# Attention in a two-layer encoder: bias subtracted on the way out of PSUM, score products of both halves side by side, denominators from a column of ones

**Profiler page.** One profiled execution on the slowest core, in us unless ns is written; L12 is line 12 of the kernel. 1 busy time (PEld: TensorE's weight loads), 2 busy tenths in 40 slices (PEclk: granted clock), 3 DMA queues, 4 the chain that ended last, 5 costly groups with the idle time before them and its releaser, 6 DMA issues.

```text
span 3391.4 us, 54958 instructions; the slowest of 8 cores (3371.2 to 3391.4 us)
## 1 busy us (share of the span) xinstructions
PE 3085.2 (91%) x22054; PEld 1831.1 (54%) x22054; DVE 1158.1 (34%) x2470; ACT 671.8 (20%) x1587; POOL 271.2 (8%) x391
## 2 busy tenths in 40 slices
PE   1299995797999999999999889989899999999997
PEld 0055552444555555555555445556566666666664
DVE  0543334424142213141222636652414414141417
ACT  1222223323000000000001546641300000000013
POOL 0000001001000000000000122410100000000000
PEclk9599996898999999999999999999899999999999
DMA  9956764244777877777752231214343444444443
GB/s 194 191 110 133 140 130 94 86 75 75 125 125 127 142 127 127 125 125 125 127 95 52 41 73 36 57 26 75 53 74 68 81 75 75 75 73 73 72 73 113
DMA packets 78139, 327.71 MB, mean 97 GB/s; under 512 B 19825, under 2 KB 39153, under 8 KB 43697
## 3 DMA queue, kind: packets, MB, share of 16 engines
q0 software_dynamic: 40432, 283.66, 47.7%
q1 hardware_dynamic: 37458, 40.54, 4.1%
HBM read 593.07 MB, written 10.19 MB: 178 GB/s over the span
## 4 chain that ended last, share of the span: by engine, by line
PE 85%; DVE 5%; DMA 3%; ACT 3%; issue 2%; SPq 2%; another core or an unknown queue 1%; POOL 0%; DVEq 0%; ACTq 0%; POOLq 0%
PE ps L308 85%; SPq L303 2%; DVE X L314 1%; DVE SCR L314 1%; ACT HB L311 1%; DMA X<-xT 1%; DVE X L317 1%; ACT SCR L311 1%; DVE SCR L681 1%; DMA RING<-wgu 1%; DMA UBraw<-UBraw 1%; POOL HB L693 0%; DMA kT_o<-UBraw 0%; DMA RING<-wpw 0%
## 5 line engine op out<-in xcount | busy, mean ns | idle before, releaser
L308 PE MATMUL ps<-HB,RING 128*128 128x384 bf16 (+2 forms) x11712 | 1946.0, 327 | 81.9 <-DVE X L317 20.7
L308 PEld LDWEIGHTS ps<-HB,RING 128*128 128x128 bf16 x11712 | 1140.4, 99 | 852.8 <-issue 159.5
L308 PE MATMUL ps<-UBraw,RING 128*128 128x384 bf16 (+3 forms) x5248 | 814.0, 313 | 1.8 <-DVE AMB L317 0.8
L308 PEld LDWEIGHTS ps<-UBraw,RING 128*128 128x128 bf16 x5248 | 492.7, 98 | 301.6 <-issue 19.2
L317 DVE SCALAR_TENSOR_TENSOR X<-ps,MOD,X 128x16 f32<-128x16 f32 (+2 forms) x1120 | 454.9, 447 | 469.9 <-PE ps L308 466.8
L314 DVE TENSOR_TENSOR UBraw<-ps,SCR 128x384 bf16<-128x384 f32 (+2 forms) x264 | 144.2, 547 | 1184.0 <-PE ps L308 1177.8
L311 ACT ACTIVATE SCR<-ps 128x416 f32<-128x416 f32 (+4 forms) x336 | 169.0, 504 | 1782.0 <-PE ps L308 1759.8
L311 ACT ACTIVATE SCR<-X 128x384 bf16<-128x384 f32 (+3 forms) x224 | 135.9, 609 | 260.0 <-DVE X L317 257.3
L308 PE MATMUL ps<-SCR,ONESB 128*128 128x384 bf16 (+3 forms) x336 | 87.7, 357 | 76.9 <-ACT SCR L311 73.1
L127 POOL DMA_DIRECT2D RING<-wgu x88 | 46.8, 531 | 1169.5 <-PE ps L308 1169.4
L311 ACT ACTIVATE SCR<-ps,UBraw 128x193 bf16<-128x193 f32 (+1 forms) x264 | 109.1, 419 | 90.7 <-DVE UBraw L1263 41.5
(11 more groups left out here) (91 smaller groups left out, 1058.9 us busy)
## 6 DMA issues: line engine op xcount, KB each, us to landing
RING<-wmod POOLq DMA_DIRECT2D x96, 1024.0 KB, 15.4
RING<-wgu POOLq DMA_DIRECT2D x88, 1024.0 KB, 8.9
RING<-wdn POOLq DMA_DIRECT2D x40, 1024.0 KB, 8.6
RING<-wpw POOLq DMA_DIRECT2D x24, 1024.0 KB, 15.4
RING<-wqkv POOLq DMA_DIRECT2D x10, 1024.0 KB, 9.0
X<-xT SPq DMA_DIRECT2D x4, 2368.0 KB, 55.2
RING<-wo POOLq DMA_DIRECT2D x8, 1024.0 KB, 8.8
X<-xT SPq DMA_DIRECT2D x8, 768.0 KB, 4.4
```

The lines of the kernel that those rows point to most:

```text
L308: return PE.emit(nc.tensor.matmul(out, lhsT=lhsT, rhs=rhs, start=start, stop=stop, **kw))
```

**Starting point.**

| what | value |
|---|---|
| median of 3 runs | 3391.57 us (3391.39 to 3393.15) |
| profiled execution, its own time | 3392.49 us |
| profiled execution, span of the slowest core | 3391.4 us (all cores 3371.2 to 3391.4) |
| TensorE (PE) busy, whole span | 3085.2 us, 91% |
| VectorE (DVE) busy | 1158.1 us, 34% |
| ScalarE (ACT) busy | 671.8 us, 20% |
| GpSimd (POOL) busy | 271.2 us, 8% |
| granted TensorE clock, mean over the slowest core | 0.961 of full speed |
| attention steps | first product with V at 1998.3 us, last at 2256.8 us |

**Computes.**

```python
def sink_attention(q, k, v, bias, valid, sinks):
    s = jnp.einsum('bnqhgd,bnkhd->bnhgqk', q, k,
                   preferred_element_type=jnp.float32) * (HEAD_DIM ** -0.5)
    s = s + bias
    if valid is not None:
        s = jnp.where(valid, s, -jnp.inf)
    sink = jnp.broadcast_to(sinks.astype(jnp.float32).reshape(N_KV_HEADS, GROUP, 1, 1),
                            s.shape[:-1] + (1,))
    p = jax.nn.softmax(jnp.concatenate([s, sink], axis=-1), axis=-1)[..., :-1]
    return jnp.einsum('bnhgqk,bnkhd->bnqhgd', p.astype(v.dtype), v)
```

**Change tried.** The host negates nothing in the bias table; instead the query projection comes out with scale -0.125, so PSUM holds minus the scores. VectorE subtracts the f32 bias from it into a new tile SS in SBUF (one for each half, used again in every step), takes the row minimum of that, and ScalarE computes exp(minimum - SS) with scale -1. The bias products, their high and low tiles and the GpSimd work that built them are gone; the mask is still a product, in the first step of a block. The four score products of a step are issued together, alternating between the two halves. V gets a column of ones after each head's 64 channels, so the product with V also gives the sum of the probabilities; the sink's exponential is copied by GpSimd and added. The copy of the turned output goes from VectorE to ScalarE, the copy of the transposes of half 1 goes to ScalarE in every third step, and the order inside a step is new.

```diff
-        VS = SLOT3[:, 2 * NKT:2 * NKT + 1024].rearrange("p (s w c) -> p s w c", w=2, c=256)
+        VS = SLOT3[:, 2 * NKT:2 * NKT + 1040].rearrange("p (s w g c) -> p s w g c", w=2, g=4, c=65)
         PB = carve(SCR, 0, (128, 2, 2, 514), BF16)
-        BH = carve(SCR, 4112, (128, 8, 386), BF16)
-        VT = carve(SCR, 10304, (128, 9, 256), BF16)
-        PT = carve(SCR, 14912, (128, 2, 512), BF16)
-        STG = carve(UBraw, 33792, (128, 2, 386), F32)
+        SS = carve(SCR, 4112, (128, 2, 386), F32)
+        VT = carve(SCR, 10304, (128, 9, 260), BF16).rearrange("p i (g c) -> p i g c", c=65)
+        PT = carve(SCR, 15104, (128, 2, 512), BF16)
+        STG = [carve(UBraw, 33792, (128, 2, 386), F32), carve(SCR, 7200, (128, 2, 386), F32)]
         MROW = carve(UBraw, 36880, (128, 386), BF16)
         NM = carve(UBraw, 37664, (128, 16), F32)
         DEN = carve(UBraw, 37728, (128, 16), F32)
+        ESK = carve(UBraw, 37792, (128, 16), F32)
...
-        ts2(MASK[:], FLAG[:], -1.0, 1e30, ALU.add, ALU.mult)
-        DVE.emit(nc.vector.tensor_scalar_mul(out=BQ8[:], in0=VTs[:, VO["bq"]:VO["bq"] + 16], scalar1=0.125))
+        ts2(MASK[:], FLAG[:], -1.0, -1e30, ALU.add, ALU.mult)
+        DVE.emit(nc.vector.tensor_scalar_mul(out=BQ8[:], in0=VTs[:, VO["bq"]:VO["bq"] + 16], scalar1=-0.125))
...
+        POOL.emit(nc.gpsimd.memset(SLOT3[:, 2 * NKT:2 * NKT + 1040], 1.0))
+        POOL.wait(POOL.tick())
         for s in range(2):
             dma(POOL, KT[:, :, 1152 + 144 * s:1280 + 144 * s], ckT[s], ld[9])
-            t_cache = dma(POOL, VS[:, s, 0, :], cv[s], ld[9])
+            t_cache = dma(POOL, VS[:, s, 0, :, 0:64], cv[s].rearrange("p (g c) -> p g c", c=64), ld[9])
...
-                DVE.emit(nc.vector.tensor_copy(out=VT[:, i, :], in_=PS[bi][:, 0:256]))
+                DVE.emit(nc.vector.tensor_copy(out=VT[:, i, :, 0:64], in_=PS[bi][:, 0:256].rearrange("p (g c) -> p g c", c=64)))
...
-        stg_sem = newsem("stg")
-        stg_t, build_tok, smm_last = {}, {}, {}
+        stg_sem = [newsem(f"stg{i}") for i in range(2)]
+        stg_t, ttr_last = {}, {}
 
         def load_stg(q):
             if q < len(bsq):
-                SP.wait(build_tok.get(q - 1))
-                stg_t[q] = dma(SP, STG, biasA[q], stg_sem)
-
-        def build(q):
-            if q < len(bsq):
-                hi, lo = [BH[:, 4 * (q % 2) + k:4 * (q % 2) + 4:2, :] for k in range(2)]
-                POOL.wait(stg_t[q], smm_last.get(q - 2))
-                POOL.emit(nc.gpsimd.tensor_copy(out=hi, in_=STG))
-                POOL.wait(POOL.tick())
-                POOL.emit(nc.gpsimd.tensor_tensor(out=lo, in0=STG, in1=hi, op=ALU.subtract))
-                build_tok[q] = POOL.tick()
+                SP.wait(ttr_last.get(q - 2))
+                stg_t[q] = dma(SP, STG[q % 2], biasA[q], stg_sem[q % 2])
...
-                            scale=0.125, bias=BQ8[:, n:n + 1])
+                            scale=-0.125, bias=BQ8[:, n:n + 1])
...
+        DVE.wait(t_kv, t_cache)
+        DVE.emit(nc.vector.memset(VT, 1.0))
+        sync(DVE)
         for i in range(11):
             v_turn(i)
         t_v = DVE.tick()
         SP.wait(t_kv, t_v, *kv_t)
-        POOL.wait(t_kv, t_v, *kv_t)
-        DVE.wait(*kv_t)
+        DVE.wait(t_v, *kv_t)
         load_stg(0)
-        build(0)
         load_stg(1)
-        build(1)
-        load_stg(2)
         DVE.emit(nc.vector.memset(PB, 0.0))
         DVE.emit(nc.vector.memset(MROW, 0.0))
+
+        for bi in (2, 3):
+            DVE.emit(nc.vector.memset(PS[bi][:, 0:386], 0.0))
         sync(DVE)
-        for o, n in ((1, 128), (193, 64)):
+        for o, n in ((0, 128), (192, 64)):
...
+        smm_tok, ssb_tok, max_tok, exp_tok, esk_tok, tr_tok, pt_tok, pv_tok, on_tok, ot_tok = ({} for _ in range(10))
+
+        def span(s):
+
+            return ((0, 193), 193) if steps[s][0] == "p" else ((0, 241), 145)
+
+        def s_mm(s):
+
             kind, x, i, q = steps[s]
-            bank = PS[2 + h]
-            bank_wait(2 + h)
-            PE.wait(q_tok[x] if kind == "p" else q_tok[4 * x + 3], build_tok[q])
+            PE.wait(q_tok[x] if kind == "p" else q_tok[4 * x + 3])
             mask = kind == "p" and i == 0
-            hp = slice(64 * h, 64 * h + 64)
-            for k in range(2):
-                mm(bank[:, 0:386], IDB[:], BH[:, 4 * (q % 2) + 2 * h + k, :], k == 0, False)
-            if mask:
-                mm(bank[:, 0:386], ONESB[0:1, :], MROW[0:1, :], False, False)
+            lo, nk = span(s)
+            for h in range(2):
+                bank_wait(2 + h)
+                if mask:
+                    mm(PS[2 + h][:, 1:385], ONESB[0:1, :], MROW[0:1, 0:384], True, False)
             for j in range(2):
-                if kind == "p":
-                    mm(bank[:, 1 + 192 * j:193 + 192 * j], QT[hp, 2048 * x + 128 * (2 * i + j):2048 * x + 128 * (2 * i + j) + 128],
-                       KT[hp, x // 4, 64 * (2 * i + j):64 * (2 * i + j) + 192], False, j == 1, tile_position=(64 * h, 0))
-                else:
-                    mm(bank[:, 1 + 193 * j:145 + 193 * j], QT[hp, 16384 + 256 * x + 128 * j:16384 + 256 * x + 128 * j + 128],
-                       KT[hp, x, 1152 + 144 * j:1296 + 144 * j], False, j == 1, tile_position=(64 * h, 0))
-            smm_tok[(s, h)] = PE.tick()
-            smm_last[q] = PE.tick()
+                for h in range(2):
+                    hp = slice(64 * h, 64 * h + 64)
+                    o = lo[j] + 1 - j
+                    if kind == "p":
+                        lhsT = QT[hp, 2048 * x + 128 * (2 * i + j):2048 * x + 128 * (2 * i + j) + 128]
+                        rhs = KT[hp, x // 4, 64 * (2 * i + j):64 * (2 * i + j) + 192]
+                    else:
+                        lhsT = QT[hp, 16384 + 256 * x + 128 * j:16384 + 256 * x + 128 * j + 128]
+                        rhs = KT[hp, x, 1152 + 144 * j:1296 + 144 * j]
+                    mm(PS[2 + h][:, o:o + nk - 1], lhsT, rhs, not mask, not mask or j == 1, tile_position=(64 * h, 0))
+            smm_tok[s] = PE.tick()
+
+        def s_bias(s, h):
+            q = steps[s][3]
+            DVE.wait(smm_tok[s], stg_t[q], exp_tok.get((s - 1, h)))
+            tt(SS[:, h, :], PS[2 + h][:, 0:386], STG[q % 2][:, h, :], ALU.subtract)
+            bank_tok[2 + h] = [DVE.tick()]
+            ssb_tok[(s, h)] = DVE.tick()
+            ttr_last[q] = DVE.tick()
 
         def s_max(s, h):
-            nk = 193 if steps[s][0] == "p" else 145
-            o = 4 * (s % 4) + 2 * h
-            DVE.wait(smm_tok[(s, h)], exp_tok.get((s - 4, h)))
-            DVE.emit(nc.vector.tensor_reduce(out=NM[:, o:o + 2], in_=PS[2 + h][:, 0:386].rearrange("p (j k) -> p j k", j=2)[:, :, 0:nk],
-                                             axis=mybir.AxisListType.X, op=ALU.max, negate=True))
+            DVE.wait(ssb_tok[(s, h)], exp_tok.get((s - 4, h)))
+            lo, nk = span(s)
+            m = 4 * (s % 4) + 2 * h
+            if steps[s][0] == "p":
+                DVE.emit(nc.vector.tensor_reduce(out=NM[:, m:m + 2], in_=SS[:, h, :].rearrange("p (j k) -> p j k", j=2),
+                                                 axis=mybir.AxisListType.X, op=ALU.min))
+            else:
+                for j in range(2):
+                    DVE.emit(nc.vector.tensor_reduce(out=NM[:, m + j:m + j + 1], in_=SS[:, h, lo[j]:lo[j] + nk],
+                                                     axis=mybir.AxisListType.X, op=ALU.min))
             max_tok[(s, h)] = DVE.tick()
 
         def s_exp(s, h):
-            nk = 193 if steps[s][0] == "p" else 145
-            ACT.wait(max_tok[(s, h)], tr_tok.get((s - 2, h)), on_tok.get(s - 4))
+            lo, nk = span(s)
+            ACT.wait(max_tok[(s, h)], tr_tok.get((s - 2, h)), esk_tok.get(s - 2))
             for j in range(2):
-                po = (0, 257 + 64)[j]
-                o = 4 * (s % 4)
-                act(PB[:, s % 2, h, po:po + nk], PS[2 + h][:, 193 * j:193 * j + nk], AF.Exp, bias=NM[:, o + 2 * h + j:o + 2 * h + j + 1],
-                    accum_out=DEN[:, o + 2 * j + h:o + 2 * j + h + 1])
-            bank_tok[2 + h] = [ACT.tick()]
+                po = (0, 321)[j]
+                m = 4 * (s % 4) + 2 * h + j
+                act(PB[:, s % 2, h, po:po + nk], SS[:, h, lo[j]:lo[j] + nk], AF.Exp, scale=-1.0, bias=NM[:, m:m + 1])
             exp_tok[(s, h)] = ACT.tick()
 
-        def s_rec(s):
-            d = DEN[:, 4 * (s % 4):4 * (s % 4) + 4]
-            DVE.wait(exp_tok[(s, 0)], exp_tok[(s, 1)])
-            DVE.emit(nc.vector.reciprocal(out=d, in_=d))
-            rec_tok[s] = DVE.tick()
+        def s_sink(s):
+
+            e = 321 + span(s)[1] - 1
+            POOL.wait(exp_tok[(s, 0)], exp_tok[(s, 1)], on_tok.get(s - 4))
+            POOL.emit(nc.gpsimd.tensor_copy(out=ESK[:, 4 * (s % 4):4 * (s % 4) + 4].rearrange("p (j h) -> p h j", h=2),
+                                           in_=PB[:, s % 2, :, 0:e + 1:e]))
+            esk_tok[s] = POOL.tick()
 
         def t_mm(s):
```

(87 more changed lines are left out.)

**Estimate beforehand.** TensorE was taken as the limit of filled attention steps, then the single buffer SS; 54 steps gaining 0.4 us give 22 us, unfilled steps nothing, memsets and vanished bias build about cancel: 3369 us, range 3354 to 3384.

**Outcome.** Run time stayed within half a per cent, down by 0.34%.

The kernel after took 3381.06 us (median of 14 runs), beside 3392.19 us for the kernel before (14 runs). The ratio is 0.9966 (95% interval 0.9957 to 0.9975), a gain of about 11.5 us where 22.6 us were forecast. Executions in which the cores of one die ran at a lower clock (three of the 14 after, one of the 14 before) are left out of this ratio and of every median and spread that follows; without them the two medians are 3379.24 and 3391.80 us. The profiled pair lies 15 us apart: 3392.49 us before, 3377.6 us after.

What follows compares the result with a forecast made beforehand.

Steps and rivals of the forecast that it cites:

- The direction: Whole kernel: faster at 0.87, same 0.08, slower 0.05, with TensorE the limit while projection products fill the attention's gaps.
- Some 54 filled steps gain 0.4 us, 22 us together: Attention steps with projection products in their gaps: each shortens by 0.4 us, 22 us in all.
- The 4.17 us: Length of an attention step before the change, from 94 reductions of prompt steps in 200 us, one sample step 48 steps.
- the 3.75 us: Filled step after the change: the loop through single buffer SS, reductions, exponentials, copy, a projection eviction and handovers, about 3.75 us.
- The mechanism given for the 3.75 us: Single buffer SS sets the step: half 1's subtraction waits for half 1's exponentials of the step before.
- about 3.2 was said: TensorE's need per attention step after the bias products go: about 3.2 us.
- 2.55 becomes about 3.2 us: VectorE's work per attention step: two subtractions of about 0.55 us each added, less the copy given to ScalarE.
- about 3.2 us were forecast too: ScalarE's work per attention step: from 2.70 to about 3.2 us, with copies gained and accumulator reads lost.
- The unfilled steps: The last ten or so attention steps, without filler: no gain, since they were never bound by products.
- The way to the other side: SS loop, two added self-waits in the normalisation and ScalarE's slower queue: 4.4 us a step, about 3405 us; slower 0.05.

**Why the prediction was wrong.**

The time of 3381 us lies inside the range that I gave, 3354 to 3384, but the gain is half of the 22.6 us that were forecast.

**The direction was right, and so was its cause.** I said that TensorE is the limit of the filled steps and that the vanished bias products free about 1 us of it a step. Measured: from the first score product to the next other product there are now 0.27 us for all four, where two stretches of 0.69 us stood. With four identity products of the same size put back ahead of the scores, and nothing else changed, the ordinary step (one with projection products in its gaps, called filler, and no block change that waits) went back from 3.73 to 4.06 us (4.07 before the change), and the kernel took 3399 to 3400 us. So the main cause of the measured gain is stated by a number: 0.75 us of products less on TensorE in each step, worth 0.33 us of a step's length. In the ordinary steps the new order, the subtraction on VectorE and the copies on ScalarE give nothing by themselves. Without the saving, the attention of the profiled run took 267.4 us against 261.3 before: the first 24 steps, which hold the three block changes that wait, lost 8.8 us, and the last eleven, which have no filler, won 1.45.

**The step that failed is "Some 54 filled steps gain 0.4 us, 22 us together".** They gained 0.25 us each. The 4.17 us from which the sum starts is the mean over a stretch that holds the long steps at block changes (5.26 us each), and the 3.75 us that it ends at is an ordinary step without them. The ordinary step came out as said, 3.73 us. Had all 54 filled steps taken that, the gain would have been 224.5 - 54 x 3.73 = about 23 us. They took 210.8 us, so the gain was 13.7 us, and the missing 9.1 us lie in the first 24 steps: 98.8 us where 24 ordinary steps take 89.6.

**What takes those 9 us is a wait that was there before and grew.** The first score products of a new query block need the eviction of its last projection tile, on ScalarE. Before the change TensorE waited 0.92 us there, three times, 2.8 us in all; after it up to 2.2 us, 5.8 us in all, and the pipeline of VectorE and ScalarE ran dry behind it. The change puts the transposes ahead of the last filler, so that TensorE has nothing to do behind it, and it puts the eviction behind a transposed copy in ScalarE's queue; which of the two weighs more was not tested. With the queries projected one step earlier the first 24 steps took 90.2 us instead of 98.8, that is 8.5 of the 9.1 us; the same edit in the kernel before moved them by 2.0 us only. Part of those 9 us is paid through the clock: TensorE ran at half clock for 6.8 to 17.1 us of these steps, depending on the core, where before it never did. I had read the wait nowhere: the page's totals hide 3 x 0.92 us, and I took the mean step for an ordinary one.

**Why the recovered time didn't all reach the end.** The early queries gave 3.8 us back after the sample step, where a bias tile was still on its way: its 386 KB took 8.0 us beside a 1024 KB weight load, and the first subtraction waited 2.57 us. Right behind that wait came 3.4 us at half clock, which cost some 1.6 of the 3.8 us. With nine of the ten bias loads left out and two tiles for the scores, those steps fell from 37.4 to 34.0 us, without a piece at half clock. Even so the kernel's time is no lower than with the two tiles and fewer bias loads alone (3373.71 against 3373.41 us); where that time went was not traced.

**The mechanism given for the 3.75 us was wrong.** I laid it to the single tile SS, which holds the subtracted scores and is used again in every step. With two tiles in turn the ordinary step was the same, 78.45 against 78.43 us for 21 steps. The second loop that I then suspected, through the transposed copy behind the exponentials in ScalarE's queue, was not it either: with the copy moved ahead the step stayed at 3.74 us, and both edits together gave 3.65 us. The number was right by chance. What sets the ordinary step stays open. The traces bound it: TensorE is busy for 67.75 of 78 us (2130 to 2208 us), that is 3.24 us a step (about 3.2 was said), and VectorE has no idle time at all in one kind of step, here one of 3.33 us from one subtraction to the next (timeline of VectorE after, core 6):

```profile
2163.62 1.02 DVE L315 TENSOR_TENSOR SCR<-ps,UBraw 128x386 f32<-128x386 f32 x2 [0.37 <-PE ps L309]
2164.56 1.00 DVE L1256 TENSOR_REDUCE UBraw<-SCR 128x2 f32<-128x386 f32 x2
2165.48 0.15 DVE L315 TENSOR_TENSOR UBraw<-ps,UBraw 128x4 f32<-128x4 f32 x1
2165.73 0.18 DVE L1333 RECIPROCAL UBraw<-UBraw 128x4 f32<-128x4 f32 x1
2166.01 0.42 DVE L315 TENSOR_TENSOR SCT<-ps,UBraw 128x256 bf16<-128x256 f32 x1
2166.36 0.68 DVE L1302 CAST SCR<-ps 128x512 bf16<-128x512 f32 x1
2166.95 1.02 DVE L315 TENSOR_TENSOR SCR<-ps,UBraw 128x386 f32<-128x386 f32 x2
```

One explanation is at hand: steps with wide filler are set by TensorE, those with narrow filler by VectorE and ScalarE, so that the mean lies above what each engine needs. The trace doesn't bear it out. Of the 21 ordinary steps, cut by their first product with V, those with 4736 or 4992 columns of filler average 3.74 us and those with 3072 or 4096 columns 3.72 us; before the change, with TensorE full, the wider ones (4608 or 4928) took 4.27 us and the narrower (4032 or less) 3.88. What the trace shows is that each engine waits for another: TensorE 9.7 us for ScalarE, ScalarE 20.6 us for VectorE's minima, VectorE 9.1 us for products. The windows of that stretch, core 6:

```profile
2130.00:2208.00 78.00, 67.75 (x724) 43.26 (x720) 63.25 (x161) 57.44 (x153) 23.73 (x37) 1.00 0.18 39
```

The sum for VectorE, "2.55 becomes about 3.2 us", is 63.25 / 78 x 3.73 = 3.0 us of busy time in the same 78 us, but a step in which it never idles takes 3.33 us: the two tiny instructions of the denominators are busy for 0.15 and 0.18 us, while the next instruction starts 0.25 and 0.28 us after them. ScalarE, for which about 3.2 us were forecast too, is busy for 57.44 / 78 x 3.73 = 2.75 us.

**The unfilled steps did gain**, 36.83 to 35.06 us for the last eleven, where nothing was forecast. And 1 us of the attention's gain (15.5 us and 0.5 ahead of it) is gone by the end of the profiled pair (15.0 us). That the medians lie 11 to 13 and not 15 us apart fits the spread: the runs after go from 3375.56 to 3388.41 us, those before from 3390.37 to 3394.53. In the longest run after, the slowest core had a mean clock of 0.950, against 0.955 in the profiled one, so more pieces at half clock may be part of it. But the next two, 3387.08 and 3385.32 us, had 0.954, and what made them long was not traced.

**The way to the other side** that I gave (a step of 4.4 us by the loop and the slower queues, about 3405 us) did not come: the ordinary step was 3.73 us. The rest of the change alone does go that way, to 3399 us with the products back (the kernel before beside it took 3392 to 3398), by the block changes and not by the ordinary steps.

**What to carry to other kernels.**

Before a mean step length goes into a sum, list the single steps: a mean over a stretch hides the few long ones, and a change that frees the bound engine leaves exactly those. When one queue is reordered, look for the results that are made just in time (here the last projection tile of a block), since a wait of 0.9 us behind a full engine grows once that engine has slack and the eviction moves back in its queue. To know what a mixed change is worth, put the removed work back as dummy work: here one profile showed that the saved products were the whole gain of the ordinary steps, and that the rest of the change cost 5 to 9 us (by core) in the first 24. And look at more than one core: cores that run the same program but differ in one piece of half clock give that piece's price.

**What the runs showed of the hardware.**

**TensorE's clock falls behind short waits, and a fall costs where TensorE is needed.** In the kernel before, the granted clock stayed at full speed from 1980 to 2256 us. After, core 6 ran at 1.2 instead of 2.4 GHz for 3.4 us each from 1998.8, 2022.7 and 2087.6 us, each time 0.4 to 1.0 us behind a wait of TensorE of 1.92, 1.74 and 2.23 us. Not every such wait is followed by a fall: on core 0 of the same run the same wait of 1.74 us was not. One such piece in a filled step cost 1.6 to 1.8 us, by cores of one run that differed in it: 6.31 to 6.36 us against 4.69 with two tiles SS and the transposed copy ahead of the exponentials (four cores each), 5.68 to 5.78 us against 4.12 with the queries projected early (seven cores and one), and 80.3 to 80.5 us against 78.72 for 21 steps with the transposed copy ahead alone (seven cores and one). Where TensorE isn't needed it costs nothing: in the run with two tiles SS and the copy ahead, the last nine steps took 28.36 us on core 1, with 6.8 us of them at full clock, and 28.36 us on core 6, at half clock throughout. Here are windows of unfilled steps, after (core 6):

```profile
2213.90:2243.90 30.00, 20.69 (x194) 13.20 (x194) 25.31 (x68) 22.05 (x60) 7.08 (x15) 0.50 0.08 23
```

and before (core 5):

```profile
2222.80:2256.00 33.20, 22.40 (x258) 12.47 (x258) 25.17 (x61) 22.75 (x90) 10.00 (x8) 1.00 0.18 33
```

After, the last nine steps ran at half clock throughout and were still shorter than before (3.13 against 3.32 us), and TensorE was idle for no longer than 0.93 us at a time in the 7 us ahead of the fall. The Trainium skill, TensorE: Matmul & The Clock Gate, Part 1, has the two levels and lays the fall to idle TensorE; this trace agrees with both levels (0.50 and 1.00 only, per piece), and shows the fall without any one long gap.

**Four score products on two halves of the array cost as much as two, 0.27 us, in either order.** The alternation of the halves isn't what does it. In the trace the four start in two pairs, 3 to 7 ns apart within a pair and 0.09 us from pair to pair, in both orders. The Trainium skill, TensorE: Matmul & The Clock Gate, Part 3, states that products in different row groups of the array run at the same time; the 0.27 us for four products, beside 0.27 us for two, agrees.

**A small load issued behind a big one is late.** On core 6 of the kernel after, four bias loads of 386 KB that were issued 2.3 to 2.9 us ahead of a 1024 KB weight load landed after 2.9 to 3.5 us. Four that were issued 1.0 us behind one landed after 8.0 to 9.3 us, 0.3 to 1.4 us behind the weights.
